# RMS norm statistics from the turned tile of x, without loading its rows

### What is the reference?

```python
mod = jax.nn.silu(c) @ w_ada + b_ada
shift, scale, gate = jnp.split(mod, 3, axis=-1)
# rms_norm(x, gain) = x * rsqrt(mean(x*x, axis=-1) + 1e-6) * gain
h = rms_norm(x, norm_gain) * (1 + scale[:, None]) + shift[:, None]
proj = h @ w_in          # w_in: 1024 x 4096, read in four blocks of columns
...                      # neighbourhood attention, retention
return x + gate[:, None] * mix
```

### Which lines change?

The loads of x's rows and their buffer are taken out. Two buffers hold `xT` in turn. ScalarE squares the turned tile into `squares`, with no sum along the row; VectorE adds its eight channel blocks to one in three additions (for both tiles at once 1,024, 512 and 256 elements per partition); TensorE multiplies the remaining block with a column of ones, which sums over the partitions. The steps behind it stay, but their places in the engines' orders change: the mean goes behind `low(g+1, A11)`, the diagonal behind the sums for `S1` and `S3`, and the spreading matmul from behind `S3` to behind `S2`. A few semaphores are merged.

```diff
-    def square_x(self, act, g):
-        act.wait_ge(self.x_in, 16 * (g + 1))
-        at_least(act, self.x_mean, g)
+    def square_x(self, act, g, par, i):
+        act.wait_ge(self.xT_in[par], 16 * (i + 1))
+        at_least(act, self.x_summed, g)
         for t in range(2):
-            self.nc.scalar.activation(self.junk[:, t], self.x[:, t], ACT.Square,
-                                      accum_out=self.x_stat[:, 0, t:t + 1]).then_inc(self.x_squared, 1)
+            self.nc.scalar.activation(self.squares[:, t].rearrange("p k t -> p (k t)"),
+                                      self.xT[par][:, t].rearrange("p k t -> p (k t)"), ACT.Square
+                                      ).then_inc(self.x_squared, 1)
+
+    def halve_x(self, eng, adds, g):
+        eng.wait_ge(self.x_squared, 2 * g + 2)
+        for n, half in enumerate((4, 2, 1)):
+            at_least(eng, self.x_halved, 3 * g + n if n else 0)
+            adds.tensor_tensor(self.squares[:, :, 0:half], self.squares[:, :, 0:half],
+                               self.squares[:, :, half:2 * half], ALU.add).then_inc(self.x_halved, 1)
+
+    def sum_x(self, pe, g):
+
+        pe.wait_ge(self.x_halved, 3 * g + 3)
+        at_least(pe, self.x_mean, g)
+        for t in range(2):
+            last = self.nc.tensor.matmul(self.sum_bank[:, t:t + 1], self.squares[:, t, 0], self.ones[:, 0:1],
+                                         start=True, stop=True)
+        last.then_inc(self.x_summed, 1)
...
@@ sync (loads), before the loop
-            x.load_x(sp, 0)
-            x.load_xT(sp, 0)
+            x.load_xT(sp, 0, 0)
...
-            x.load_x(sp, 1)
+            x.load_xT(sp, 1, 1)
...
-            x.load_xT(sp, 1)
-            x.load_x(sp, 2)
+            x.load_xT(sp, 2, 0)
@@ sync, for each pair
                     if ahead >= 3:
-                        x.load_x(sp, g + 3)
-                    if ahead >= 2:
-                        x.load_xT(sp, g + 2)
+                        x.load_xT(sp, g + 3, 1 - par)
@@ vector, before the loop
+            x.halve_x(dve, nc.vector, 0)
             x.mean_x(dve, 0)
...
             w.make_lo(dve, 0, S1)
+            x.halve_x(dve, nc.vector, 1)
             w.sum_t4(dve)
+            x.low(dve, 0, A12)
             x.mean_x(dve, 1)
-            x.low(dve, 0, A12)
             x.make_diagonal(dve, 1)
@@ vector, for each pair
                     if ahead >= 1:
-                        x.norm_x(dve, g + 1)
+                        x.norm_x(dve, g + 1, 1 - par, b + par)
                     if ahead >= 2:
-                        x.mean_x(dve, g + 2)
+                        x.halve_x(dve, nc.vector, g + 2)
                     if first:
                         w.make_lo(dve, 0, S2)
-                    if ahead >= 2:
-                        x.make_diagonal(dve, g + 2)
                     if ahead >= 1:
                         x.low(dve, g + 1, A11)
...
+                    if ahead >= 2:
+                        x.mean_x(dve, g + 2)
...
                         for j in (S1, S3):
                             x.sum_up(dve, g + 1, j)
+                        if ahead >= 2:
+                            x.make_diagonal(dve, g + 2)
                         x.split_sum(dve, g + 1, S3)
@@ tensor
             pe.wait_ge(ident_made, 4)
+            x.sum_x(pe, 0)
             x.spread_rstd(pe, 0)
...
                         f.multiply(pe, g, j, 0 if first else None)
+                        if first and j == A11:
+                            x.sum_x(pe, 1)
                         if first and j == S4:
                             x.spread_rstd(pe, 1)
-                        if j == S3 and ahead >= 2:
+                        if j == S1 and ahead >= 2:
+                            x.sum_x(pe, g + 2)
+                        if j == S2 and ahead >= 2:
                             x.spread_rstd(pe, g + 2)
```

More of the change, by code:

```diff
@@ L213, in __init__ @@
         self.rows_made = sem("rows_made")
-        self.silu_made, self.mod_summed, self.mod_made = sem("silu_made"), sem("mod_summed"), sem("mod_made")
+        self.silu_made, self.mod_summed = sem("silu_made"), sem("mod_summed")
         self.cols_made = sem("cols_made")
@@ L272, in make_columns @@
             last = nc.vector.tensor_copy(self.one_seq[:, s, 8:16], self.mod_cols[:, 0:8, s])
-        last.then_inc(self.mod_made, 1)
+        last.then_inc(self.cols_made, 1)
 class Weights:
@@ L463, with __init__ @@
 class Front:
-    def __init__(self, nc, ctx, sems, base, product, x_pairs, xT_pairs, one_seq, ident, half_eps, rstd_bank, wait_apart):
+    def __init__(self, nc, ctx, sems, base, product, xT_pairs, one_seq, ident, half_eps, sum_bank, rstd_bank, wait_apart):
         self.nc, self.product = nc, product
         sem = lambda n: sems.enter_context(nc.semaphore(f"a_{n}"))
-        self.x_pairs, self.xT_pairs, self.one_seq, self.ident = x_pairs, xT_pairs, one_seq, ident
-        self.half, self.rstd_bank, self.wait_apart = half_eps, rstd_bank, wait_apart
+        self.xT_pairs, self.one_seq, self.ident = xT_pairs, one_seq, ident
+        self.half, self.sum_bank, self.rstd_bank, self.wait_apart = half_eps, sum_bank, rstd_bank, wait_apart
         place = Places(nc, "a", base + STAGE_AT)
-        self.xT, self.x, self.h_full = place("xT", [P, 2, KB, P]), place("x", [P, 2, D]), place("h_full", [P, 2, D])
-        self.junk = place("junk", [P, 2, D], BF16)
+        self.xT, self.h_full = [place(f"xT{par}", [P, 2, KB, P]) for par in range(2)], place("h_full", [P, 2, D])
+        self.squares = place("squares", [P, 2, KB, P])
         self.ones, self.diagonal = place("ones", [P, P]), place("diagonal", [P, 2, P])
-        self.x_stat = place("x_stat", [P, 3, 2])
+        self.x_stat = place("x_stat", [P, 2, 2])
         assert place.next_at <= base + SUMS_AT
-        self.x_in, self.xT_in = sem("x_in"), sem("xT_in")
-        self.x_squared, self.x_mean, self.x_rstd = sem("x_squared"), sem("x_mean"), sem("x_rstd")
+        self.xT_in = [sem("xT_in0"), sem("xT_in1")]
+        self.x_squared, self.x_halved, self.x_summed = sem("x_squared"), sem("x_halved"), sem("x_summed")
+        self.x_mean, self.x_rstd = sem("x_mean"), sem("x_rstd")
         self.diagonal_made, self.rstd_spread, self.x_normed = sem("diagonal_made"), sem("rstd_spread"), sem("x_normed")
@@ L484, in pair_of, with load_xT @@
         return PAIRS - 1 - g
[L486 to L492, removed]
+    def load_xT(self, sp, g, par):
+        self.wait_apart(sp, self.x_normed, 2 * (g - 1))
+        sp.dma_start(self.xT[par][:], self.xT_pairs[self.pair_of(g)].rearrange("t p k n -> p t k n")
+                     ).then_inc(self.xT_in[par], 16)
     def store(self, sp, g, j):
@@ L496, in store @@
         self.product.store(sp, j, self.pair_of(g))
-    def square_x(self, act, g):
-        act.wait_ge(self.x_in, 16 * (g + 1))
-        at_least(act, self.x_mean, g)
+    def square_x(self, act, g, par, i):
+        act.wait_ge(self.xT_in[par], 16 * (i + 1))
+        at_least(act, self.x_summed, g)
         for t in range(2):
-            self.nc.scalar.activation(self.junk[:, t], self.x[:, t], ACT.Square,
-                                      accum_out=self.x_stat[:, 0, t:t + 1]).then_inc(self.x_squared, 1)
+            self.nc.scalar.activation(self.squares[:, t].rearrange("p k t -> p (k t)"),
[14 more added lines that the diff above has]
+        last.then_inc(self.x_summed, 1)
     def mean_x(self, dve, g):
-        dve.wait_ge(self.x_squared, 2 * g + 2)
-        self.nc.vector.tensor_scalar(self.x_stat[:, 1], self.x_stat[:, 0], 1.0 / D, EPS, ALU.mult,
+        dve.wait_ge(self.x_summed, g + 1)
+        self.nc.vector.tensor_scalar(self.x_stat[:, 0], self.sum_bank[:, 0:2], 1.0 / D, EPS, ALU.mult,
                                      ALU.add).then_inc(self.x_mean, 1)
@@ L511, in rstd_x @@
         pool.wait_ge(self.x_mean, g + 1)
-        self.nc.gpsimd.tensor_tensor(self.x_stat[:, 2], self.x_stat[:, 1], self.half[:, 0:2],
+        self.nc.gpsimd.tensor_tensor(self.x_stat[:, 1], self.x_stat[:, 0], self.half[:, 0:2],
                                      ALU.pow).then_inc(self.x_rstd, 1)
@@ L518, in make_diagonal @@
         for t in range(2):
-            last = self.nc.vector.tensor_scalar(self.diagonal[:, t], self.ident[:], self.x_stat[:, 2, t:t + 1], None,
+            last = self.nc.vector.tensor_scalar(self.diagonal[:, t], self.ident[:], self.x_stat[:, 1, t:t + 1], None,
                                                 ALU.mult)
@@ L530, in spread_rstd, with norm_x @@
         last.then_inc(self.rstd_spread, 1)
-    def norm_x(self, dve, g):
+    def norm_x(self, dve, g, par, i):
         dve.wait_ge(self.rstd_spread, g + 1)
-        dve.wait_ge(self.xT_in, 16 * (g + 1))
+        dve.wait_ge(self.xT_in[par], 16 * (i + 1))
         at_least(dve, self.product.h_made, PRODUCTS * g)
         for t in range(2):
-            self.nc.vector.tensor_tensor(self.h_full[:, t].rearrange("p (k t) -> p k t", k=KB), self.xT[:, t],
```

(29 more changed lines are left out.)

### What did one profiled run look like?

The page is one execution under the profiler, slowest core; times in us unless marked ns, Lnnn a source line. Parts: engine busy times, 40 slices in busy tenths (PEclk is TensorE's granted clock), DMA queues, the critical chain, the costliest instruction groups (busy, mean ns, idle before and its releaser), DMA issues.

```text
span 2872.4 us, 48665 instructions
## 1 busy us (share of the span) xinstructions
PE 2758.2 (96%) x15656; PEld 2317.6 (81%) x15656; DVE 1792.3 (62%) x3536; ACT 981.4 (34%) x2008; POOL 851.8 (30%) x947
## 2 busy tenths in 40 slices
PE   5999999999998999999999999999999889999999
PEld 2777787888887788888788888878889778888887
DVE  6777776665556455555655555557777667777765
ACT  4555555222224111111311111137887751111110
POOL 1233433566764332200000000013343333333332
PEclk7999999999999999999999999999999999999999
DMA  8899998799888778866755555679899756565553
GB/s 324 308 333 356 338 342 328 272 336 320 290 298 288 264 263 283 275 214 202 280 194 194 196 194 197 200 239 258 259 303 271 237 186 215 196 208 200 201 203 133
DMA packets 269302, 732.34 MB, mean 255 GB/s; under 512 B 33077, under 2 KB 100661, under 8 KB 263131
## 3 DMA queue, kind: packets, MB, share of 16 engines
q1 hardware_dynamic: 232571, 626.22, 64.0%
q0 software_dynamic: 36608, 104.57, 11.2%
HBM read 503.44 MB, written 235.04 MB: 257 GB/s over the span
## 4 chain that ended last, share of the span: by engine, by line
PE 64%; DVE 2%; issue 1%; ACT 1%; DMA 0%; POOL 0%; DVEq 0%; ACTq 0%; POOLq 0%
PE proj L425 26%; PE t_bank L2375 8%; PE t_bank L2096 4%; PE o_bank L2113 4%; PE s_bank L2375 4%; PE o_bank L2375 4%; PE s_bank L2086 4%; PE extra L1639 3%; PE extra L1627 1%; PE s_bank L2365 1%; PE s_bank L2357 1%; PE extra L1651 1%; PE extra L1650 1%; PE extra L1619 1%; PE o_bank L2123 0%
## 5 line engine op out<-in xcount | busy, mean ns | idle before, releaser
L425 PE MATMUL proj<-w_hi,h 128*128 128x512 f32 x4160 | 1344.7, 397 | 32.6 <-DVE f_c L441 14.2
L425 PEld LDWEIGHTS proj<-w_hi,h 128*128 128x128 f32 x4160 | 789.1, 190 | 204.3 <-issue 24.4
L425 PE MATMUL proj<-w_lo,h 128*128 128x512 f32 x2080 | 816.3, 392 | 0.0
L425 PEld LDWEIGHTS proj<-w_lo,h 128*128 128x128 f32 x2080 | 395.2, 190 | 76.7
L1892 POOL CAST q_block<-q_strip 128x512 fp32r<-128x512 f32 x80 | 52.6, 658 | 924.6 <-DMA q_strip<-q_d 681.7
L1930 ACT ACTIVATE probs<-biased,neg_max 128x360 f32<-128x360 f32 (+3 forms) x320 | 218.3, 684 | 73.0 <-DVE neg_max L1996 72.7
L2281 ACT ACTIVATE o_m_hi<-s_bank 128x512 fp32r<-128x512 f32 x80 | 43.5, 595 | 420.8 <-PE s_bank L2365 420.8
L441 DVE TENSOR_TENSOR f_y<-proj,f_x 128x512 f32<-128x512 f32 x80 | 55.2, 690 | 190.3 <-ACT f_x L438 190.3
L1996 DVE CUSTOM_DVE_ANT_0 biased<-s_bank,bias_table 128x360 f32<-128x360 f32 (+3 forms) x320 | 165.0, 553 | 3.4 <-PE s_bank L2086 3.3
L2096 PE MATMUL t_bank<-ident,probs 128*120 128x128 f32 (+2 forms) x1056 | 147.1, 277 | 8.7 <-DVE probs_T L2005 3.8
L546 ACT ACTIVATE a_h_full<-a_h_full,one_seq 128x128 f32<-128x128 f32 x320 | 127.7, 484 | 69.5 <-DVE a_h_full L537 64.8
(11 more groups left out here) (172 smaller groups left out, 5024.8 us busy)
## 6 DMA issues: line engine op xcount, KB each, us to landing
h<-h_d SPq DMA_DIRECT2D x406, 512.0 KB, 4.5
h_d<-h SPq DMA_DIRECT2D x140, 512.0 KB, 4.5
k_strip<-kT_d SPq DMA_DIRECT2D x12, 1920.0 KB, 16.3
a_x<-in_x SPq DMA_DIRECT2D x20, 1024.0 KB, 8.2
a_xT<-in_xT SPq DMA_DIRECT2D x20, 1024.0 KB, 9.9
kT_d<-k_k_parts POOLq DMA_DIRECT2D x80, 256.0 KB, 6.7
q_strip<-q_d SPq DMA_DIRECT2D x40, 512.0 KB, 7.1
o_x<-in_x SPq DMA_DIRECT2D x40, 512.0 KB, 4.3
```

The source lines that it names most:

```text
L425: last = self.nc.tensor.matmul(bank, h[:, side, k, :], w_side[:, k, :], start=(BEGINS[j] and k == 0 and n == 0), stop=(k == 3 and n == 2), ...
```

### How fast was the old version?

| | before |
|---|---|
| median of three runs (lowest to highest) | 2873.6 us (2870.55 to 2879.32) |
| the profiled execution: its own time, its span | 2874.25 us, 2872.4 us |
| TensorE (PE), VectorE (DVE), ScalarE (ACT), GpSimd (POOL) busy | 96%, 62%, 34%, 30% |
| 20 to 40 us: PE, DVE, ACT busy | 9.88, 8.02, 5.78 us of 20; granted clock 0.77 |
| 40 to 60 us: PE, DVE, ACT busy | 9.73, 19.62, 16.84 us of 20; granted clock 0.59 |
| 60 to 80 us: PE, DVE, ACT busy | 14.74, 18.59, 13.04 us of 20; granted clock 0.88 |
| 300 to 400 us: PE, DVE, ACT busy | 96.00, 72.51, 58.13 us of 100; granted clock 0.98 |
| 300 to 400 us: DMA engines busy | 0.96, at 356 GB/s |
| loads of x rows in the value stage | 20 of 1,024 KB, 8.2 us to landing |

### What was predicted before the run?

The prediction took VectorE's order, not memory, to set the pace. It added 8 us at the start and 8 us in the middle, less about 2 for lighter memory traffic, and predicted 2888 us, range 2870 to 2903.

### Faster or slower?

New time over old: 1.0085, so slower.

The changed kernel took 2900.09 us (median of four runs, 2899.59 to 2901.59) against 2874.3 us (four runs) before on the same chip: a ratio of 1.0085, with an interval of 1.0068 to 1.0103. It is some 26 us slower.

What follows compares the result with a forecast made beforehand.

Steps and rivals of the forecast that it cites:

- the start: First pairs: additions and new matmuls delay the first norm about 3 us, and the chain comes out some 8 us later.
- the middle: Later pairs: the diagonal, 0.48 us, moves behind the sums, costing about 0.5 us in each of some 17 pairs, 8 us.
- lighter memory traffic: Whole kernel: the loads that go save DMA time, taken off the predicted loss as about 2 us.
- the waits name engines and not memory: Where the change acts, waits are for engines and VectorE's order sets the pace, so little saved DMA time returns.
- VectorE's ring: Later pair: VectorE's sums wait 2.56 us for ScalarE, then it frees a bank TensorE awaits 1.87 us, then the next norm.
- ties it to VectorE earlier: Later pairs: TensorE's sum makes TensorE depend on VectorE sooner; its weight loads cost a few tenths a pair.
- mostly within its waits: Later pairs: the few tenths a pair of TensorE's weight loads for the sum fall mostly in time TensorE already waits.
- The stated way to come out not slower: TensorE falls back some 3 us against VectorE, its 14.2 us of bank waits go, first pairs lose only 5: about 2866 us.

### Why was the prediction right in direction and short in size?

The forecast was 2888 us, slower by some 14 us, from 8 us at the start, 8 us in the middle and 2 us back from lighter memory traffic; 2900.09 us came out. In short: a sum by TensorE was put, in an engine that works in written order, ahead of two products that VectorE itself is soon to wait for, and it waits for new VectorE work. With that one wait put one product later (the sum behind `S3` instead of `S1`) the stage ended 9.3 us earlier (the first turn of a tile in the next stage at 531.4 instead of 540.7 us; 515.8 us before the change) and the kernel took 2893.15 us. The other large part, 7.0 us, is the start, where the additions lie in VectorE's chain; with them cut down to one column for three pairs 5.0 us came back there.

Below, a pair's time is the step from one ScalarE copy of product `A11` to the next. In every fourth pair GpSimd subtracts on the weights of a later stage and delays VectorE; an ordinary pair is neither that one nor the one behind it. Up to that first turn the changed kernel lost 24.9 us: 7.0 at the start (to the copy of the second pair), 14.4 in the middle (from there to the copy of the last pair), 3.5 behind it.

**That the loads taken out would return little, since the waits name engines and not memory: right.** Squares of the first pair began at 26.64 us, as before (26.67 us). The DMA share from 300 to 400 us fell from 0.96 to 0.76, and no pair of the middle got shorter than the 20.05 us which the kernel before takes when GpSimd leaves VectorE alone. The 2 us taken off for lighter traffic did not appear.

**The start, forecast at 8 us: right, at 7.0 us.** Three additions cost 2.40 us a pair (estimated 2.3). The first norm began 2.95 us later (forecast about 3), the second product at 65.63 us (forecast about 65). What the forecast rightly did not do is to count TensorE's 13.82 us of waiting there as loss: with the additions cut down it still waited 10.96 us for the sum, and the copy of the second pair came 4.96 us earlier.

**The middle, forecast at 8 us from the diagonal, which was to lengthen VectorE's ring by about 0.5 us a pair: the term was mis-sized and its mechanism was another.** It measured 14.4 us. The step that failed is that TensorE's sum "ties it to VectorE earlier", at a few tenths a pair "mostly within its waits". This tie is the main cause: with the sum one product later the middle lost 4.2 us instead of 14.4. It makes a new ring, a round of waits that each pair must run through: additions, TensorE's sum, products `S3` and `S2`, ScalarE's copy of `S2`, the VectorE addition that takes it (`f_y`), the next norm, the next additions. In one ordinary pair of the changed kernel VectorE works without a pause from `f_y` at 306.10 us to the end of the additions at 319.73 us, 13.63 us; from there TensorE, ScalarE and the short waits between them take 6.89 us to the next `f_y` at 326.62 us. Together that is 20.52 us, the 20.53 to 20.55 us of an ordinary pair. Before, with the second half of this ring open, 20.05 us were enough where GpSimd did not disturb.

Every fourth pair shows what the ring does with a disturbance. While GpSimd subtracts, VectorE's subtractions take 1.67 us instead of 0.69. The Trainium skill, page "SBUF — State Buffer", section "Who interferes with whom", says that a VectorE instruction with two inputs in SBUF contends with a GpSimd instruction that reads SBUF, and one with at most one input there does not, outside the modes in which VectorE uses two ports; the trace agrees, for the addition at 176.52 us, one of whose inputs is in a bank of PSUM, took 0.68 us beside the same subtractions. Casts, with one input, slowed as well, from 0.42 to 0.90 us; in which mode they ran no run shows.

Before the change the pair behind the disturbed one recovered (20.10 us), since TensorE had `S3` done before it waited, and waited 1.39 us. Changed, it waited 4.21 us, and the granted clock over the next 7 us was 0.58, mostly the lower of its two levels: the sum took 1.01 us and the 24 matmuls of `S3` and `S2` 7.79 us. In the ordinary pair above they took 0.61 and about 5.6 us. The pair took 23.15 us, and the 2.6 us above an ordinary one are this difference. Against 20.10 us before, four such pairs give 12 of the 14.4 us. With the sum behind `S3` they took 20.57 us. With GpSimd's subtractions left out of both kernels they were gone, the middle lost 7.2 us, half a microsecond in each pair, and the distance at the first turn fell from 24.9 to 16.8 us.

**The diagonal, which carried the forecast's middle, does not hold an ordinary pair in the changed kernel.** That such a pair is longer by the forecast's half microsecond is a coincidence. With the diagonal put back into VectorE's idle time three steps from `f_y` to `f_y` still took 20.54 us, VectorE waiting 0.43 us for the copy; the six others between the disturbances, of 20.69 to 20.88 us, each hold a VectorE cast that took 0.57 to 0.66 us instead of 0.42. VectorE's own ring with the diagonal is the shorter one: with the sum behind `S3` the one step without such a cast took 20.28 us, so the diagonal is worth about 0.25 us a pair there (an estimate against 20.02 to 20.08 before), not 0.48. Nor is TensorE's new work as such the cause: leaving out the sums' matmuls but not their wait shortened an ordinary pair from 20.54 to about 20.41 us.

**Not foreseen: the hand-over to the next stage, 3.5 us.** From the copy of the last pair to the first turn of the next stage it takes 49.8 us instead of 46.3. The next weights land later behind that copy: ScalarE's first work on them starts 11.2 us after it, before 9.5 us. VectorE's addition that frees a bank stands behind its work on these weights, so TensorE's last product waits 3.38 us for the bank instead of 1.72. In the 6.2 us behind that wait the granted clock is 0.52 and 15 matmuls start; before it was 1.00, with 27. All six kernels with the changed order took 49.5 to 50.8 us there, with a wait of 2.98 to 4.96 us and a clock of 0.51 to 0.76 behind it. The kernel before without GpSimd's subtractions took 47.8 us, with 2.74 us and 0.76. No run was made on it, and why the weights land later stays open.

The stated way to come out not slower, about 2866 us (its terms, 2873.6 less 14.2 and plus 5, give 2864), was that TensorE falls back against VectorE so that its waits for the bank go. Its first half did happen: between 100 and 470 us these waits fell from 9.9 us to none. But 22.4 us of waits for the additions came in their place.

### What carries over to other kernels?

On an engine that works in written order, price a small new step by the last wait in front of it and by who waits for the work behind it, not by its own length: 0.6 us of matmuls cost little, their wait one product too early cost 9 us. Of two rings of nearly equal length (20.54 and 20.28 us a pair here) the longer hides the other, so taking a cost out of the shorter gives nothing; read both lengths before expecting a return. And test a schedule against the disturbed pair, not only the ordinary one: slack that looks idle may be what absorbs another engine's bursts.

### What did the runs show of the hardware that was not expected?

Two matmuls of a 128 x 128 tile with a single column (four instructions in the trace, 0.250 us each in the median) took 0.61 us for a pair of tiles, as long as the two that spread over 128 columns (0.60 us; 0.275 us each): at this size the number of columns hardly showed.

GpSimd's four subtractions cost the kernel before just what they took from VectorE. Beside them five of its instructions, two subtractions and three casts, took 4.2 us longer in all; four groups make 17 us, and with the subtractions left out the kernel took 2855.72 us, 17.2 us less, a ratio of 0.9939 (0.9914 to 0.9963).

Issuing a DMA from GpSimd can slow VectorE too. A cast of 512 elements per partition with nothing on GpSimd beside it took 0.41 or 0.42 us from 140 to 470 us of all eight traces; beside GpSimd's issuing of one store it took up to 0.70 us, though not every time. Such casts came in most ordinary pairs of the runs with the sum behind `S3` and with the diagonal moved, and in few of the changed kernel, so that pairs of like rings took 20.54 to 20.88 us. No run isolates this.
